# The last query tile at the end of both attentions, and its top-k beside layer 0's attention

## The edit

The top-k of the last query tile moves out of the scores' stage: VectorE does its 16 pairs one at a time in steps 0 to 20 of layer 0's attention. The scores of this tile go straight into the mask's row, where they are turned into the mask. The evictions and rotations of the first group's queries move into the scores' stage. Both attentions take their quads in another order: for each group the query tiles 0 to 2, and then the last query tile of all four groups (steps 24 to 31). All queries stay in the tile of the outputs, so no group waits for the buffer of another. The parts of the query products come in fours, at four of each group's six steps. The samples' keys are spread over steps 18 to 31, the filler ahead of them is gone, and VectorE spreads the rows in layer 0 too. The hunks below leave out what only follows from this (buffers, the same index in other helpers).

```diff
@@ pe_score, act_score
                     mm_half(pe, h, (0, 3), HK * h, HK, h == 0, h == 1, mid="at_mm" if h else None)
+                if x >= NSC - 1:
+                    pe_qrot(pe, 0, 0, x - NSC + 1, True)
...
-            act.wait_ge(S("at_mm"), 1)
-            act.activation(v520(sq[:, 0, :]), pair(0), ACT.Copy).then_inc(S("at_raw"), 1)
...
+                if x == 16:
+                    act.wait_ge(S("at_mm"), 1)
+                    act.activation(v520(OT[:, 0, :]), pair(0), ACT.Copy).then_inc(S("at_raw"), 1)
...
@@ dve_topk
-            for qt in range(1, QT):
+            for qt in range(1, QT - 1):
...
+            dve.wait_ge(S("sc_tile"), 1)
+            for t in range(2):
+                rope(dve, 0, t, True)
...
-        PICKS = [2, 4, 8, 10, 12, 16, 18, 20]
-        COUNTS = [0, 2, 4, 8, 10, 12, 16, 18]
+        BEST = [s for s in range(22) if s % 4 != 3][0:NSEL_P // 8] + [22]
+        PICKS = [2, 5, 8, 11, 14, 17, 20, 23]
+        COUNTS = [0, 3, 6, 9, 12, 15, 18, 21]
         NSTEP = NKV * NST
-        QPARTS = ({0: (0, 1, 2), 1: (3, 4), 2: (5, 6, 7), 4: (8, 9, 10), 5: (11, 12), 6: (13, 14, 15)},
-                  {0: (0, 1, 2), 1: (3,), 2: (4, 5, 6), 3: (7,), 4: (8, 9, 10), 5: (11, 12), 6: (13, 14), 7: (15,)})
+        QUADS = ([(k // 3, k % 3) for k in range(3 * NKV)] + [(g, QT - 1) for g in range(NKV)],) * 2
+        PART0 = {0: range(0, 4), 1: range(4, 8), 3: range(8, 12), 4: range(12, 16)}
+        PARTS = ({6 * g + x: (g + 1, parts) for g in range(NKV - 1) for x, parts in PART0.items()},) * 2
+        ROTS = {6 * g + x: (g + 1, t) for g in range(NKV - 1) for x, t in ((2, 0), (5, 1))}
+        RAWS = (ROTS, ROTS)
+        HIGHS = ({0: (1, 1), 4: (2, 0), 5: (2, 1), 10: (3, 0), 11: (3, 1)},) * 2
+        KEYS = ([()] * 18 + [(s - 18,) for s in range(18, 24)] + [(6, 7), (8, 9)] + [(s - 16,) for s in range(26, 32)],) * 2
...
@@ pe_keys
-            pe_busy(pe, 2 * QPAIR + m % 2, 2 if m < 8 else 1)
...
@@ act_attn
-                if l == 0 and s % 2 == 0 and s >= 4:
-                    spread_rows(act, lambda out, x: act.activation(out, x, ACT.Copy), l, (s - 4) // 2)
...
@@ dve_attn
+            def late_best(s):
+
+                scores, m8 = maskP[:, QT - 1, :], small[:, 16:24]
+                if s < 22:
+                    linked(dve.max(m8, scores))
+                    linked(dve.match_replace(scores, m8, scores, TAKEN))
+                else:
+                    linked(dve.tensor_scalar(scores, scores, 0.5 * TAKEN, NEG, ALU.is_gt, ALU.mult))
...
-            if l == 0:
-                for t in range(2):
-                    rope(0, t, True)
...
+                if l == 0 and s in BEST:
+                    late_best(s)
...
-                    if l == 1:
-                        spread_rows(dve, dve.tensor_copy, l, (s - 4) // 2)
+                    spread_rows(dve, dve.tensor_copy, l, (s - 4) // 2)
                     outputs((s - 4) // 2)
@@ pool_attn
+            per = len([k for k in range(QT * NKV) if QUADS[l][k][0] == 0 and k < 4])
             for g in range(2, NKV):
-                for qt in range(QT - 1):
-                    spread(QT * (g - 2) + qt)
+                for k in range(per * (g - 2), per * (g - 1) - 1):
+                    spread(k)
                 split_low(pool, f"q{l}", g, 0, 0)
-                spread(QT * (g - 1) - 1)
+                spread(per * (g - 1) - 1)
+                split_low(pool, f"q{l}", g, 0, 1)
+                pool.wait_ge(S("w_lo"), half_no(f"q{l}", g, 0, 1) + 1)
                 samples(g - 1)
-                split_low(pool, f"q{l}", g, 0, 1)
...
-            for k in range(QT * (NKV - 2), QT * NKV):
+            for k in range(per * (NKV - 2), QT * NKV):
                 spread(k)
-                if k == QT * (NKV - 2) + 1:
+                if k == per * (NKV - 2) + 1:
                     gather(pool, f"K{l}", 0, 3, K, 3)
-                if k == QT * (NKV - 1) - 1:
+                if k == per * (NKV - 1) - 1:
...
```

More of the change, by code:

```diff
@@ L274, in build @@
         crow = part(FF)
-        qflat = part(GR * TOK, 0)
-        qbuf = qflat.rearrange("p (b a t) -> p b a t", b=2, a=2)
+        spareA = part(GR * TOK, 0)
         kflat = part(NKV * TOK)
@@ L297, in build @@
         ikws = part(72)
-        iqN = OT[:, 0:NIH // 2, :]
+        iqN = spareA.rearrange("p (k t) -> p k t", k=NIH // 2)
         ikT = part(TOK)
@@ L307, in build @@
         iwbd = part(P)
+        rotS = part(TOK)
         Rsb = fm.rearrange("p b t -> p (b t)")[0:64, 0:PAST + 1]
@@ L317, in build @@
         rl = part(16)
-        tally = part(PAST + 1)
+        tally = spareA[:, 0:PAST + 1]
         vmore = part(NPG * PC, work0)
@@ L329, in build, with early @@
         at[0] = A_N - KC * TOK
-        def early(n, lo=[0]):
+        def early(n, lo=[4 * TOK]):
             lo[0] += n
@@ L335, in early @@
             return otflat[:, lo[0] - n:lo[0]]
-        lfT = early(PAST + 1)
-        cs = early(PAST + 1)
+        lfT = spareA[:, 0:PAST + 1]
+        cs = spareA[:, PAST + 1:2 * (PAST + 1)]
         lgx = early(P)
@@ L385, in late_values @@
         def late_values(x):
-            return as_pages((qflat, kflat, mflat, vmore)[x])
+            return as_pages((spareA, kflat, mflat, vmore)[x])
         def turned_keys(pages, c):
@@ L1220, in act_score @@
                         split_high(act, "q0", 0, 0, h)
-            act.wait_ge(S("at_mm"), 1)
-            act.activation(v520(sq[:, 0, :]), pair(0), ACT.Copy).then_inc(S("at_raw"), 1)
-            act.wait_ge(S("w_used"), used("q0", 0, 0))
-            act.activation(v520(sq[:, 1, :]), pair(3), ACT.Copy).then_inc(S("at_raw"), 1)
+                if x == 16:
+                    act.wait_ge(S("at_mm"), 1)
+                    act.activation(v520(OT[:, 0, :]), pair(0), ACT.Copy).then_inc(S("at_raw"), 1)
+                    act.wait_ge(S("w_used"), used("q0", 0, 0))
+                    act.activation(v520(OT[:, 1, :]), pair(3), ACT.Copy).then_inc(S("at_raw"), 1)
         def pool_score(pool):
@@ L1238, in pool_score @@
                     pool.wait_ge(S("sc_acc"), u)
-                scores, x = sc[:, 2, :], relu_tile(u)
+                scores, x = maskP[:, QT - 1, :], relu_tile(u)
                 if u == 2 * NIH:
@@ L1291, in dve_topk @@
                     causal(dve, ch, 2)
-                if qt == 3:
-                    dve.wait_ge(S("sc_tile"), 1)
                 for n in range(NSEL_P // 8):
@@ L1329, in pe_qpart, with pe_qrot @@
                     ins.then_inc(S("at_mm"), 1)
-        def pe_qrot(pe, g, n, t, source=None):
-            if source is not None:
+        def pe_qrot(pe, g, n, t, first=False):
+            if first:
                 pe.wait_ge(S("at_pair"), n * 2 + (t + 1))
+                pe.wait_ge(S("at_raw"), n * 2 + 2)
             pe.wait_ge(S("at_raw"), n * 2 + (t + 1))
-            x = qbuf[:, g % 2, t, :] if source is None else source[:, t, :]
+            x = OT[:, 2 * g + t, :]
             for half in range(2):
@@ L1345, in pe_turn @@
             return ins
-        def pe_busy(pe, bank, n):
-            for _ in range(n):
-                pe.matmul(ps[:, bank, :], wH[:, 0, 0, 0:P], wH[:, 0, 1:3, :].rearrange("p k c -> p (k c)"), start=True, stop=True)
         def pe_keys(pe, l, m):
@@ L1373, in logits @@
             def logits(s):
-                g, qt, t = s // NST, s % NST // 2, s % 2
-                w = (qt + 1) * P
-                if s % NST < 2:
+                g, qt = QUADS[l][s // 2]
+                t, w = s % 2, (qt + 1) * P
+                if qt == 0:
                     q_ready(pe, l, n0 + g, t)
@@ L1389, in logits @@
                     lo = HD * e
-                    ins = pe.matmul(ps[:, e, 0:w], qbuf[lo:lo + HD, g % 2, t, qt * P:qt * P + P], kdup[lo:lo + HD, g, 0:w],
+                    ins = pe.matmul(ps[:, e, 0:w], OT[lo:lo + HD, 2 * g + t, qt * P:qt * P + P], kdup[lo:lo + HD, g, 0:w],
                                     start=(l == 0), stop=True)
@@ L1394, in turns @@
             def turns(s):
-                qt = s % NST // 2
+                qt = QUADS[l][s // 2][1]
                 for e in range(2):
@@ L1405, in values @@
             def values(k):
-                g, qt, bank = k // QT, k % QT, 4 + k % 2
+                (g, qt), bank = QUADS[l][k], 4 + k % 2
                 pe.wait_ge(S("at_pt"), U0 + 4 * k + 4)
@@ L1419, in values @@
                 ins.then_inc(S("at_otr"), 1)
-            for t in range(2):
-                if l == 0:
[L1423 to L1426, removed]
             if l == 1:
+                for part in range(16):
+                    pe_qpart(pe, "q1", 0, n0, part)
                 pe.wait_ge(S("cum_lo"), 1)
@@ L1430, in pe_attn @@
             for s in range(NSTEP + 2):
-                g, x = s // NST, s % NST
                 if s < NSTEP:
@@ L1437, in pe_attn @@
                     values((s - 3) // 2)
[L1438 to L1446, removed]
+                if s in PARTS[l]:
```

(85 more changed lines are left out.)

## What the kernel has to compute

```python
def dsa_attend(q, iq, iw, qpos, k, v, ik, kpos, n_sel):       # layer 0; n_sel is 128 for the prompt
    dots = jnp.einsum('bqhd,bsd->bqhs', iq, ik)
    score = jnp.einsum('bqhs,bqh->bqs', jax.nn.relu(dots), iw)
    score = jnp.where(causal[None], score, -jnp.inf)
    top_score, idx = lax.top_k(score, n_sel)                  # per query
    ...                                                       # k and v of the picked keys
    logits = jnp.einsum('bqkgd,bqnkd->bqkgn', qg, ks) * (HEAD_DIM ** -0.5)
    p = jax.nn.softmax(jnp.where(valid, logits, -jnp.inf), axis=-1)
    return jnp.einsum('bqkgn,bqnkd->bqkgd', p, vs)

def fox_attend(q, cq, qpos, k, v, ck, kpos):                  # layer 1
    logits = jnp.einsum('bqkgd,bskd->bkgqs', qg, k) * (HEAD_DIM ** -0.5) + (cq_ - ck_)
    p = jax.nn.softmax(jnp.where(causal, logits, -jnp.inf), axis=-1)
    return jnp.einsum('bkgqs,bskd->bqkgd', p, v)
```

## Where the time went without the edit

| | before |
|---|---|
| median of 3 runs | 1571.67 us |
| the profiled execution's own time | 1570.12 us |
| its span in the trace | 1568.0 us |
| TensorE busy | 1489.4 us (95%) |
| VectorE busy | 700.7 us (45%) |
| ScalarE busy | 646.9 us (41%) |
| GpSimd busy | 217.6 us (14%) |
| share of TensorE in the chain of waits | 83% |

### One profiled run, no edit

One profiled execution on the slowest core, in us unless ns is written; L12 is line 12 of the kernel. 1 busy time (PEld: TensorE's weight loads), 2 busy tenths in 40 slices (PEclk: granted clock), 3 DMA queues, 4 the chain that ended last, 5 costly groups with the idle time before them and its releaser, 6 DMA issues.

```text
span 1568.0 us, 29838 instructions
## 1 busy us (share of the span) xinstructions
PE 1489.4 (95%) x12090; PEld 1323.2 (84%) x12090; DVE 700.7 (45%) x1423; ACT 646.9 (41%) x1182; POOL 217.6 (14%) x320
## 2 busy tenths in 40 slices
PE   7888889998999999999999979999899999999998
PEld 5784567756989999999999867765899999999998
DVE  1537966644363333334344523343364434435444
ACT  5424346663243434344333545673144323334324
POOL 0230622231010000000000532211020000000012
PEclk9898789998999999999999989999999999999999
DMA  9437630047226363635042131035522322322211
GB/s 311 131 130 259 207 135 28 28 146 274 73 83 201 124 201 123 199 125 190 26 146 60 41 136 55 28 108 223 171 65 81 105 83 82 105 80 73 93 56 55
DMA packets 154470, 189.78 MB, mean 121 GB/s; under 512 B 6773, under 2 KB 148381, under 8 KB 150070
## 3 DMA queue, kind: packets, MB, share of 16 engines
q1 hardware_dynamic: 145010, 148.42, 29.6%
q0 software_dynamic: 5504, 36.18, 6.2%
q10 hardware_dynamic: 3856, 3.79, 0.8%
HBM read 183.73 MB, written 4.83 MB: 120 GB/s over the span
## 4 chain that ended last, share of the span: by engine, by line
PE 83%; DVE 6%; issue 4%; DMA 3%; ACT 2%; POOL 2%; SPq 0%; ACTq 0%; DVEq 0%; PEld 0%; POOLq 0%; PEldq 0%
PE ps L555 58%; PE ps L1322 4%; PE ps L1402 2%; PE ps L1390 2%; PE ps L1413 2%; PE ps L581 2%; PE ps L1344 2%; PE ps L1703 1%; PE ps L592 1%; DMA ring<-in_w_in_b 1%; PE ps L661 1%; POOL wL L539 1%; DMA ring<-in_w_ada 1%; PE ps L1418 1%; PE ps L1387 1%
## 5 line engine op out<-in xcount | busy, mean ns | idle before, releaser
L555 PE MATMUL ps<-hH,wH 128*128 128x260 f32 x2608 | 534.4, 286 | 15.8 <-DVEq L422 6.1
L555 PE MATMUL ps<-hH,wL 128*128 128x260 f32 x2608 | 528.3, 284 | 0.0
L555 PE MATMUL ps<-hL,wH 128*128 128x260 f32 x2608 | 527.9, 284 | 0.0
L539 DVE TENSOR_TENSOR wL<-ring,wH 128x1024 fp32r<-128x1024 f32 (+1 forms) x168 | 200.1, 1193 | 523.3 <-ACT wH L533 522.4
L555 PEld LDWEIGHTS ps<-hH,wH 128*128 128x128 f32 x2608 | 405.1, 190 | 25.7 <-issue 10.3
L533 ACT ACTIVATE wH<-ring 128x1024 fp32r<-128x1024 f32 (+1 forms) x182 | 187.9, 1033 | 550.2 <-PE ps L555 532.4
L555 PEld LDWEIGHTS ps<-hH,wL 128*128 128x128 f32 x2608 | 405.0, 190 | 0.0
L555 PEld LDWEIGHTS ps<-hL,wH 128*128 128x128 f32 x2608 | 405.0, 190 | 0.0
L1479 ACT ACTIVATE arena<-arena 128x128 f32<-128x128 f32 (+3 forms) x128 | 72.2, 565 | 86.4 <-DVE arena L1547 73.7
L2035 POOL COPY arena<-arena 128x10 f32 (+1 forms) x44 | 11.0, 250 | 516.5 <-ACT arena L1938 516.5
L1547 DVE CUSTOM_DVE_ANT_0 arena<-ps,const 128x128 f32<-128x128 f32 (+3 forms) x64 | 31.4, 490 | 83.8 <-issue 82.4
(11 more groups left out here) (317 smaller groups left out, 1700.6 us busy)
## 6 DMA issues: line engine op xcount, KB each, us to landing
ring<-in_w_ada SPq DMA_DIRECT2D x48, 1024.0 KB, 7.7
ring<-in_w_up SPq DMA_DIRECT2D x44, 1024.0 KB, 5.1
ring<-in_w_down SPq DMA_DIRECT2D x16, 1024.0 KB, 5.4
ring<-in_w_in_a SPq DMA_DIRECT2D x8, 1024.0 KB, 7.2
ring<-in_w_down SPq DMA_DIRECT2D x8, 768.0 KB, 4.5
ring<-in_w_in_b SPq DMA_DIRECT2D x6, 1024.0 KB, 5.3
ring<-in_w_o_a SPq DMA_DIRECT2D x4, 1024.0 KB, 10.1
ring<-in_w_o_b SPq DMA_DIRECT2D x4, 1024.0 KB, 8.9
```

What stands on the lines that cost most here:

```text
L539: eng.tensor_tensor(wL[:, h, 0:nk, 0:cols], panel_view(s)[:, HK * h:HK * h + nk, 0:cols], wH[:, h, 0:nk, 0:cols].bitcast(F32), ALU.subtrac ...
L555: ins = pe.matmul(ps[:, 2 * p + half, 0:HT], w[:, h, kc, t * P:t * P + P], mov[:, k0 + kc, half * HT:half * HT + HT], start=(first and kc ...
```

## Measured

The edit cost 0.60% of the run time.

The changed kernel takes 1579.49 us, the median of 7 runs (1578.38 to 1582.43), against 1571.67 us: slower, with a ratio of 1.0060 (95% interval 1.0047 to 1.0073). By the ratio that is 9.4 us; the two medians alone differ by 7.8 us, as one of the 7 runs of the kernel before took only 1565.21 us.

What follows compares the result with a forecast made beforehand. TensorE was taken as nearly the bound in both attentions. Filler -11, last eight steps +3, top-k +8 and group boundaries -3 summed to -3 us, giving 1568.5 us, between 1558 and 1580.

Steps and rivals of the forecast that it cites:

- The top-k comes off nothing in the scores' stage: Scores' stage: about 23 us of top-k leaves VectorE, but TensorE's work ends later, so nothing comes off the stage's end.
- The top-k beside layer 0's attention costs 8 us: Layer 0's attention: TensorE and VectorE, both nearly full, wait for each other, losing 2 to 3 us a group, 8 us.
- The filler's going gives 11 us: Both attentions: 24 filler matmuls a layer go, 5.6 us in each, 11 us in all, called certain.
- The order of quads gives 3 us at group boundaries and loses 3 us in the last eight steps: Attentions: three boundaries give 3 us in layer 0; ScalarE limits the last eight wide steps, costing 3 us for both layers.
- The start counts as nothing: Start of attention: logits perhaps 2 us earlier, GpSimd's gathers and first low half some 2 us later; counted as nothing.
- The way named as the strongest to the other side: Layer 0's first 18 steps at VectorE's pace, about 30 us a group instead of 27, idler tail: 1580 us; slower 0.32.

## Review

### Why the prediction was wrong

The change made the kernel 0.60% slower (9.4 us by the ratio), and the forecast was 3 us faster. Two costs of about equal size outweigh the gain of the filler. The costs are read from a chain of kernels between the one before and the changed one: without the filler, then with all of the change but its top-k, then the whole change. Ratios are to the kernel before.

- **The top-k comes off nothing in the scores' stage: right.** VectorE stood idle for 27.95 us there after the change. With the last tile's top-k put back alone, ahead of the rotations, the attention started within 0.6 us of the changed kernel's, and the kernel took as long as before the change (ratio 1.0001, 0.9988 to 1.0015).
- **The top-k beside layer 0's attention costs 8 us: right in size, at 9.3 us (0.59%), but by luck.** It was put down to two full engines waiting for each other at every step. The runs show a loss in some steps alone, and next to none in the others. Where a step has both a rotation and a pair (0.71 and 0.69 us), the pair stands in VectorE's queue ahead of the rotation's read of PSUM, for which TensorE's next query product waits: 6.5 us over steps 1 to 18, nearly all of which went when the pairs stood in other steps, and another 0.9 us behind step 17. The rest of the 3.8 us that steps 18 to 24 lose is in part pairs with no product beside them. Doing the rotation ahead of the pair in the same step got back only 3.4 us of the 6.5, and lost 1.8 us more in steps 18 to 24. Part of either loss is TensorE's clock, which the forecast did not count: with the top-k beside it, layer 0's attention takes 10.8 us longer, and 4.5 us of that is more busy time of TensorE for the same 868 matmuls (127.73 against 123.19 us, at a mean granted clock of 0.96 against 0.98).
- **The filler's going gives 11 us: somewhat less.** Taken out of the kernel before, alone, it gives 0.56%, 8.8 us; in that trace 3.0 us in layer 0's attention and 5.0 us in layer 1's.
- **The order of quads gives 3 us at group boundaries and loses 3 us in the last eight steps, so nothing: this step failed.** The new order and what came with it, with the top-k out of the way and without filler in either kernel, takes 0.57% more than the old one (1.0001 against 0.9944), about 8.9 us: 3.6 us in layer 0's attention and 5.5 us in layer 1's. With layer 1 alone put back to the old order and spacing of its products, its attention went from 127.80 to 122.30 us. The three boundaries were not idle time to be had: before the change TensorE was without work for 0.34 us in a whole group of layer 0 (31.96 of 32.30 us busy), from which the forecast itself had read that the order can give back little, and for 1.9 of 127.67 us in layer 1. And the last eight steps were priced against ScalarE's busy time, where their price is what TensorE does not get done beside them. Two wide steps take 8.19 us with 18 matmuls of a query product beside them and 8.19 us with no product, only transposes of keys. For layer 1 the order is shown by a run, though not apart from the spacing of the products; for the 3.6 us of layer 0 no run parts the order from the rest of the change.
- **The start counts as nothing: not shown to be wrong.** The first logits came 2.3 us earlier, as forecast, and the first query product, which waits for GpSimd, 1.7 us later, about as forecast. But that product starts 2.4 us later than in the kernel before also when only the filler is gone from it, so the 1.7 us lie within what the start varies by.

So -8.8 us for the filler, +8.9 us for the order with what came with it, and +9.3 us for the top-k make the +9.4 us. As ratios along a chain they must add up, and each holds to about 3 us; the windows of the two attentions, one trace each, say -8.0, +9.1 and +10.5 us. The main cause is thus that work for which there was room (the top-k in an idle VectorE, the wide steps beside query products) was moved to where there was none. The way named as the strongest to the other side, VectorE setting the pace of layer 0's first 18 steps at 30 us a group and a thinner tail that idles more, 1580 us in all, came close in the time, 1579.49 us, but not by its pace: up to the logits of step 18 it took 82.96 us, 27.7 us a group, which is what the forecast itself had (25 us and 2 to 3 us of waiting). The tail does idle, in both layers, and that layer 1, with no top-k, would lose its own filler's gain to the order was in neither.

The Trainium skill, in "Perfetto Trace Analysis", section "Optimization Strategy", says that where the most contended engine changes over time, interleaving those stretches may improve the time. Here it did not: the top-k, moved from a stage with 27.95 us of idle VectorE into one where VectorE stands in TensorE's chain, cost 9.3 us.

### What to carry to other kernels

Before work is moved off an engine's queue in one stage, read whether that engine's end is what the stage waits for; here it was ahead by 3.7 us, so the move had nothing to give at that end. Price a step by what the bounding engine gets done beside it, not by the busy time of the engines in it: a step whose own chain goes round three engines leaves TensorE room for independent work, here 18 matmuls in two wide steps, and the room is lost where that work has run out. Before work is put into an engine's queue, see what stands behind it there that another engine waits for: up to step 18 the same pair cost next to nothing in a step without a rotation and 0.8 us or more in one with it. And a busy sum of 95% hides filler: take filler out alone before reordering, since a gain from it can hide the loss of the rest.

### What the hardware showed

The granted clock was below full speed in three stretches of layer 0's attention after the change. The first 24 matmuls of the query product, after TensorE's idle 6.32 us, took 5.54 us at a granted clock of 0.50 (the lower of the levels 1.2 and 2.4 GHz), where 24 take 2.88 us at full clock; the kernel before begins this product at a low clock too (0.66 over its first 5.52 us). At 259.56 us 24 took 4.67 us, with a granted clock of 0.63 in that stretch (between the two levels), after 5.56 us in which TensorE was busy for 3.72 us and its longest gap was 1.52 us. At 304.91 us 12 matmuls of the values took 2.83 us at a granted clock of 0.52, after 5.16 us in which TensorE was busy for 3.20 us; with the top-k back in the scores' stage the same 12 took 1.52 us at 1.00. The last two falls came where VectorE's pairs had made TensorE wait, and the trace with the top-k back has neither: behind its first 5.55 us the granted clock there is 1.00 to the end of the attention.

A top-k pair on 512 elements takes VectorE 0.69 us for the maxima, 0.09 us for loading them and 0.68 us for the replacing. The Trainium skill, in "VectorE: DVE Perf Modes", section "The TRN2 errata — SBUF-src ops pay a fixed extra latency per instruction", gives (N + 151) / 0.96 ns for a float32 add of N elements, by which an add of 520 elements is an estimate of 0.70 us. The trace agrees: the rotation's add of 520 elements (line 1519) takes 0.70 us.
